# A mixture of experts with its less used experts in fours of 32 slots, and the long filters' spectra made between its steps

**Profile.** How to read it: one execution, slowest core, us unless ns; L and a number is a source line. 1 busy time by engine, 2 the same in 40 slices (tenths; PEclk the granted TensorE clock), 3 DMA queues, 4 the chain that set the end, 5 groups by cost and what they waited for, 6 DMA issues and landing times. The chain is left out here.

```text
span 1711.3 us, 18177 instructions
## 1 busy us (share of the span) xinstructions
PE 1462.9 (85%) x6234; PEld 819.5 (48%) x6234; DVE 882.2 (52%) x2004; ACT 320.0 (19%) x639; POOL 500.9 (29%) x540
## 2 busy tenths in 40 slices
PE   7999989999999999989999998584949493939376
PEld 6866646343434444348865778531414141414122
DVE  3987025232232323246125369988483939481844
ACT  3123313101111101030134011421212121221010
POOL 3000000000000000000000025777767767767673
PEclk9999998999999999999999999897979797969699
DMA  9739493999999999975220229999999999999996
GB/s 319 256 112 388 163 368 142 428 425 428 429 429 428 429 429 428 426 280 193 99 99 1 87 91 375 409 409 409 409 409 409 409 407 409 409 396 409 409 397 264
DMA packets 135278, 565.40 MB, mean 330 GB/s; under 512 B 11497, under 2 KB 17430, under 8 KB 122732
## 3 DMA queue, kind: packets, MB, share of 16 engines
q1 hardware_dynamic: 60588, 295.66, 43.2%
q0 software_dynamic: 74416, 268.84, 39.8%
q10 hardware_dynamic: 208, 0.09, 0.0%
HBM read 563.49 MB, written 1.06 MB: 330 GB/s over the span
## 5 line engine op out<-in xcount | busy, mean ns | idle before, releaser
L1016 PE MATMUL psum<-ring,arena 128*128 128x512 f32 x772 | 352.9, 613 | 170.4 <-DMA ring<-in_peer_v_dram,attnT 170.4
L409 PE MATMUL psum<-ring,arena 128*64 128x512 f32 (+1 forms) x1552 | 343.8, 594 | 1.4 <-DVE arena L1822 1.4
L2117 DVE CUSTOM_DVE_ANT_0 scratch<-ring,psum 128x1024 f32<-128x1024 f32 x216 | 260.0, 1220 | 160.5 <-DMA ring<-in_peer_u_dram,attnT 152.6
L1016 PEld LDWEIGHTS psum<-ring,arena 128*128 128x128 f32 x772 | 148.7, 196 | 371.8 <-issue 229.7
L1162 POOL DMA_INDIRECT dft<-in_peer_u_dram,attnT x10 | 9.5, 948 | 1002.9 <-DVE attnT L2087 998.7
L409 PE MATMUL psum<-actT,ring 128*128 128x256 f32 (+1 forms) x1424 | 259.7, 344 | 7.5 <-issue 3.9
L409 PEld LDWEIGHTS psum<-actT,ring 128*128 128x128 f32 x1424 | 232.8, 193 | 34.6 <-issue 11.5
L1162 POOL DMA_INDIRECT ring<-in_peer_v_dram,attnT x218 | 209.6, 962 | 71.6 <-issue 56.6
L1162 POOL DMA_INDIRECT ring<-in_peer_u_dram,attnT x216 | 203.7, 943 | 86.3 <-issue 48.4
L409 PEld LDWEIGHTS psum<-ring,arena 128*64 128x64 f32 (+1 forms) x1552 | 110.5, 137 | 219.3 <-issue 205.8
L1439 ACT ACTIVATE arena<-ident,attnT 128x128 f32<-128x128 f32 x226 | 85.8, 398 | 275.4 <-PE psum L1016 273.2
(11 more groups left out here) (390 smaller groups left out, 1426.1 us busy)
## 6 DMA issues: line engine op xcount, KB each, us to landing
ring<-in_w_gate_dram SPq DMA_DIRECT2D x32, 2048.0 KB, 12.2
ring<-in_w_up_dram SPq DMA_DIRECT2D x32, 2048.0 KB, 16.7
ring<-in_w_down_dram SPq DMA_DIRECT2D x32, 2048.0 KB, 14.3
ring<-in_w_in_dram SPq DMA_DIRECT2D x15, 2048.0 KB, 15.9
ring<-in_ada_w_dram SPq DMA_DIRECT2D x12, 2048.0 KB, 11.3
ring<-in_w_out_dram SPq DMA_DIRECT2D x4, 2048.0 KB, 8.0
ring<-in_peer_wq_dram SPq DMA_DIRECT2D x4, 2048.0 KB, 13.3
ring<-in_w_attn_out_dram SPq DMA_DIRECT2D x2, 2048.0 KB, 8.3
```

The costliest lines, as they stand in the source:

```text
L409: return nc.tensor.matmul(o, lhsT, rhs, start=(k == 0), stop=(k == n - 1))
L1016: last = nc.tensor.matmul(psum[:, 4 + 2 * t + n, :], diag[:, i, :], rowbufs[b][:, n * 512:(n + 1) * 512], start=first, stop=final)
L2117: V.tensor_tensor_reduce(dotjunk[:, i % junk, :], rowbufs[b], x, 1.0, 0.0, ALU.mult, ALU.add, dots[:, t, k:k + 1]).then_inc(ev("dotted"), 1)
```

**Old kernel.**

| what | value |
|---|---|
| time, median of 3 (lowest to highest) | 1716.63 us (1713.6 to 1717.77) |
| profiled execution: its time / its span | 1713.11 us / 1711.3 us |
| TensorE busy | 1462.9 us (85%) |
| VectorE busy | 882.2 us (52%) |
| ScalarE / GpSimd busy | 320.0 us / 500.9 us |
| read from HBM | 563.49 MB, 330 GB/s over the span |

**Reference program.**

```python
def hierarchical_moe(xn, w_group, b_group, w_expert, b_expert, w_gate, w_up, w_down):
...
    def run_block(args):
        tok, wt, e = args
        xb = xt[tok]
        hmid = jax.nn.silu(xb @ w_gate[e]) * (xb @ w_up[e])
        return (hmid @ w_down[e]) * wt[:, None].astype(xb.dtype)
...
def implicit_filters(L, w1, b1, w2, b2, w3, b3, w4, freq):
...
    k = jnp.concatenate([fwd, jnp.zeros_like(fwd[:1]), bwd[:0:-1]], axis=0)
    k = k / (jnp.sum(jnp.abs(k), axis=0, keepdims=True) + EPS)
    return jnp.fft.rfft(k, axis=0)
```

**Change tried.**

- The first four experts keep 64 slots. Of the others, those with more than 32 tokens ("hot") are placed behind them with 64 slots; the rest get 32 slots and are worked through in fours (`narrow_steps`): two pairs of experts are loaded and multiplied one after the other, but share one gather, one transpose of the weights' matrix and one `mix`. The order is made on VectorE from the counts, and SyncE reads the expert of every load from the second step's successor on from that list.
- The absolute sums (`filter_abs` with the absolute values), the spectra (`filter_spectra`) and their scaling (`filter_out`) leave the first stage and run between the experts' steps, ahead of the last four pairs.
- In the look-up layer `picks_of(2)` runs after `weigh(1)`, not ahead of `dots_of(1)`.

```diff
-STEPS = EXPERTS // 2
-MAXSTEPS = (EXPERTS + EXTRA) // 2
+NARROW = 32
+FIXED = 4
+MAXHOT = 2 * T // (NARROW + 1)
+PAIRS, MAXPAIRS = EXPERTS // 2, (EXPERTS + EXTRA) // 2
+LATE = 4
+MINWIDE, MAXWIDE = FIXED // 2, (FIXED + EXTRA + MAXHOT + 1) // 2
...
+        trips = sb("trips", [1, 3], I32)
...
-        absb = arena2[:, 2560:3584].rearrange("p (a c) -> p a c", a=2)
+        absb = actT[:, :, :].rearrange("p k t -> p (k t)").rearrange("p (a c) -> p a c", c=CH)
+        rnorm = kdup[:, :, :]
...
-            filter_abs(0)
             landed(place1, "o0")
             for g in range(2):
                 emptied(pe, f"yb{g}")
             for i in range(4):
                 out_unit(place1, "a", 0, yactT, i)
             ada_columns(0)
-            filter_abs(1)
-            pe.wait_ge(ev("tables_in"), 16 * 6)
-            filter_spectra(0)
-            filter_spectra(1)
+            pe.wait_ge(ev("stage_ready"), 2)
...
+            def both_narrow(bank_, lhs, slots, cols, nk, done, a):
+
+                for k in range(nk):
+                    for h in range(2):
+                        w = ring[:, slots + h, :].rearrange("p (k n) -> p k n", k=nk)
+                        r = slice(CAP * a + NARROW * h, CAP * a + NARROW * (h + 1))
+                        last = mm(psum[r, bank_, :], lhs[:, k, r], w[:, k, cols], k, nk)
+                last.then_inc(ev(done), 1)
...
-            with pe.Fori(0, n_iter) as i:
+            n_iter = pe.value_load(trips[0:1, 0:1], min_val=PAIRS, max_val=MAXPAIRS)
+            n_wide = pe.value_load(trips[0:1, 1:2], min_val=MINWIDE, max_val=MAXWIDE)
+
+            with pe.Fori(0, n_wide) as i:
...
+            def narrow_T(a):
+
+                r = slice(CAP * a, CAP * (a + 1))
+                for k in range(4):
+                    last = nc.tensor.transpose(psum[:, 2, k * BOTH + CAP * a:k * BOTH + CAP * (a + 1)], hcols[r, k, :], ident[r, r])
+                last.then_inc(ev("hidT_full"), 1)
+
+            def narrow_steps(lo, hi):
+
+                with pe.Fori(lo, hi, 2) as i:
+
+                    landed_both(0, i)
+                    pe.wait_ge(ev("rowsT_ready"), i + 1)
+                    pe.wait_ge(ev("mixed"), 4 * i + 1)
+                    both_narrow(3, xT, 0, slice(0, FF), KD, "gate_full", 0)
+                    landed_both(2, i)
+                    pe.wait_ge(ev("mixed"), 4 * i + 2)
+                    both_narrow(4, xT, 2, slice(0, FF), KD, "up_full", 0)
+                    pe.wait_ge(ev("pairx_ready"), 2 * i + 4)
+                    rows_T(0, 4)
+                    pe.wait_ge(ev("hid_ready"), i + 1)
+                    pe.wait_ge(ev("mixed"), 4 * i + 4)
+                    pe.sem_inc(pe_step, 1)
+                    narrow_T(0)
+                    landed_both(4, i)
+                    pe.wait_ge(ev("hidT_ready"), i + 1)
+                    for n in range(2):
+                        both_narrow(5 + n, hidT, 4, slice(n * 512, (n + 1) * 512), 4, f"down_full{n}", 0)
+                    landed_both(0, i + 1)
+                    both_narrow(3, xT, 0, slice(0, FF), KD, "gate_full", 1)
+                    landed_both(2, i + 1)
+                    both_narrow(4, xT, 2, slice(0, FF), KD, "up_full", 1)
+                    pe.wait_ge(ev("pairw_ready"), 2 * i + 4)
+                    pe.wait_ge(ev("mixed"), 4 * i + 3)
+                    pe.sem_inc(pe_step, 1)
+                    for t in range(NT):
+                        last = nc.tensor.transpose(psum[:, 7, t * P:(t + 1) * P], pairw[:, t, :], ident[:, :])
+                    last.then_inc(ev("pairT_full"), 2)
+                    rows_T(4, KD).then_inc(ev("rowsT_full"), 2)
+                    pe.wait_ge(ev("hid_ready"), i + 2)
+                    pe.sem_inc(pe_step, 1)
+                    narrow_T(1)
+                    landed_both(4, i + 1)
+                    pe.wait_ge(ev("hidT_ready"), i + 2)
+                    for n in range(2):
+                        both_narrow(5 + n, hidT, 4, slice(n * 512, (n + 1) * 512), 4, f"down_full{n}", 1)
+                    pe.wait_ge(ev("pairT_ready"), i + 2)
+                    for n in range(2):
+                        pe.wait_ge(ev(f"y_ready{n}"), i + 2)
+                        for t in range(NT):
+                            mm(psum[:, MIX_BANK[n, t], :], pairT[:, t * P:(t + 1) * P], yrow[:, n * 512:(n + 1) * 512], 0, 1) \
+                                .then_inc(ev("mix_full"), 1 if n or t else 5)
+
+            mid = pe.value_load(trips[0:1, 2:3], min_val=PAIRS - LATE, max_val=MAXPAIRS - LATE)
+            narrow_steps(n_wide, mid)
+            pe.wait_ge(ev("tables_in"), 16 * 6)
+            pe.wait_ge(ev("mixed"), mid * 4 + 4)
+            pe.wait_ge(ev("rowsT_ready"), mid + 1)
+            pe.sem_inc(pe_step, 1)
+            filter_spectra(0)
+            filter_abs(0)
+            filter_abs(1)
+            filter_spectra(1)
+            for b in range(8):
+                pe.wait_ge(bank_read[b], fills[b])
+            narrow_steps(mid, n_iter)
...
-            with sp.Fori(1, STEPS - 1) as i:
+            for i in range(1, FIXED // 2):
                 expert_step(i, (2 * i, 2 * i + 1))
-            sp.wait_ge(ev("trips_ready"), 1)
-            n_iter = sp.value_load(trips[0:1, 0:1], min_val=STEPS, max_val=MAXSTEPS)
-            with sp.Fori(STEPS - 1, n_iter) as i:
+            sp.wait_ge(ev("trips_ready"), 2)
+            n_iter = sp.value_load(trips[0:1, 0:1], min_val=PAIRS, max_val=MAXPAIRS)
+            with sp.Fori(FIXED // 2, n_iter) as i:
                 expert_step(i, [sp.value_load(elist[0:1, bass.ds(i * 2 + h, 1)], min_val=0, max_val=EXPERTS - 1) for h in range(2)])
...
-            n_iter = act.value_load(trips[0:1, 0:1], min_val=STEPS, max_val=MAXSTEPS)
-            with act.Fori(0, n_iter) as i:
+            n_iter = act.value_load(trips[0:1, 0:1], min_val=PAIRS, max_val=MAXPAIRS)
+            n_wide = act.value_load(trips[0:1, 1:2], min_val=MINWIDE, max_val=MAXWIDE)
+            with act.Fori(0, n_wide) as i:
...
+                nc.scalar.activation(silu[r, :], psum[r, 3, :], ACT.Silu).then_inc(ev("silu_ready"), 1)
...
+                with act.Fori(lo, hi, 2) as i:
+                    narrow_silu(0, i)
+                    narrow_hidden(0, i)
+                    narrow_silu(1, i)
+                    act.wait_ge(ev("pairT_full"), i + 2)
+                    nc.scalar.activation(pairT, psum[:, 7, 0:T], ACT.Copy).then_inc(ev("pairT_ready"), 2)
+                    narrow_hidden(1, i)
+                    act.wait_ge(ev("down_full0"), i + 2)
+                    nc.scalar.activation(yrow[:, 0:512], psum[0:BOTH, 5, :], ACT.Copy).then_inc(ev("y_ready0"), 2)
...
+            mid = act.value_load(trips[0:1, 2:3], min_val=PAIRS - LATE, max_val=MAXPAIRS - LATE)
+            narrow_steps(n_wide, mid)
+            narrow_steps(mid, n_iter)
...
-                if o:
-                    full(dve, "habs0")
-                for t in range(NT):
-                    f, g = filt[:, t, 2 * o, :], filt[:, t, 2 * o + 1, :]
-                    v(V.scalar_tensor_tensor(absb[:, t, :], f, -1.0, f, ALU.mult, ALU.max))
-                    v(V.scalar_tensor_tensor(rn, g, -1.0, g, ALU.mult, ALU.max))
-                    v(V.tensor_tensor(absb[:, t, :], absb[:, t, :], rn, ALU.add), "abs_ready")
...
+                total = rnorm[:, o, :]
+                last(V.tensor_scalar(total, full(dve, f"habs{o}"), EPS, None, ALU.add), f"habs{o}")
+                v(V.reciprocal(total, total))
                 for part in range(2):
                     full(dve, f"sp{o}{part}1")
                     for fr in range(NT):
-                        last(V.tensor_tensor(spec[:, o, part, fr, :], full(dve, f"sp{o}{part}{fr}"), rn, ALU.mult), f"sp{o}{part}{fr}")
+                        last(V.tensor_tensor(spec[:, o, part, fr, :], full(dve, f"sp{o}{part}{fr}"), total, ALU.mult), f"sp{o}{part}{fr}")
...
-            filter_out(0)
-            filter_out(1)
             v(V.tensor_copy(stat("dummy", 1), epscol[:, 0:1]), "stage_ready")
...
+            v(V.tensor_scalar(hot[:, FIXED:], cnt[:, FIXED:], float(NARROW), None, ALU.is_gt))
+            v_pair(V.tensor_copy(ext0, ext))
+            v_pair(V.tensor_copy(hot0, hot))
+            v_done()
...
+            n_extra, n_hot, after, np_, nw_, wn_ = (stat(nm, 1) for nm in ("n_extra", "n_hot", "after", "np", "nw", "wn"))
...
+            v(V.tensor_scalar(np_, n_extra, float(PAIRS), None, ALU.add))
...
+            v(V.tensor_scalar(n_extra, n_extra, 2.0, None, ALU.mult))
...
+            v(V.tensor_copy(trips[:, 1:2], nw_[0:1, :]), "trips_ready")
+            v(V.tensor_tensor(lead, hot_upto, hot0, ALU.subtract))
+            v(V.tensor_tensor(place, iota[:, 0:EXPERTS], lead, ALU.subtract))
+            v(V.tensor_scalar(place, place, after, None, ALU.add))
+            v(V.scalar_tensor_tensor(lead, lead, n_extra, place, ALU.add, ALU.subtract))
```

(173 more changed lines are left out.)

**Outcome.** The kernel now needs 1.6% more time.

The changed kernel takes 1741.39 us (median of 7, 1737.22 to 1742.15) against 1713.89 us (median of 8, 1710.5 to 1717.77): the ratio is 1.0155, 95% interval [1.014, 1.017]. It is slower by about 27 us.

A forecast was written before the change was run, and what follows sets the result against it. The prediction took the loads to bound the experts' stage: 7 us later there, 3 us won in the first stage, 3 us lost to the order, 1 us won by the picks. It forecast 1721 us, range 1704 to 1733.

The forecast's parts named there:

- the experts' stage: Expert steps: bound by loads, ending at 750 us with the filters' stop, against 743 before, or 7 us later.
- the pause between the experts' steps: Between expert steps: filters stop TensorE about 23 us; the ring holds one step, so the DMA then stands still.
- the balance of pause and fours: Experts' stage: about 14 us of standing DMA against an end at 736 instead of 743 us; 7 us later.
- The idle time: Loads during the filters' work: once the ring fills, the DMA stands still about 14 us, never regained.
- The gain of the fours: Experts' stage: narrow fours share one mix and one gather; without the filters it ends at 736 instead of 743 us.
- the bound by the loads: Experts' stage: from the first refill at 283 us, 15 loads of 29.4 us end at 724; last products add 12.
- The first stage: Before the experts: loses 13.90 us of spectra, but next weights land near 142 us, so only 3 us are gained.
- Making the order on VectorE: Ahead of the first gather: about 27 small VectorE operations added, about 3 us after slack.
- The moved picks: Look-up layer, picks run after `weigh(1)`: may give 1 us.
- The rival of the prediction: Experts' stage: TensorE limits, filters fit its slack, first stage gains more; about 1705 us; chance of faster 0.33.

**Why the prediction was wrong.**

The forecast was 1721 us, 4 us above the 1716.63 us known then, with a range to 1733 us; it was 1741.39 us. (The four terms of the forecast, 7 us less 3, plus 3, less 1, add up to 6 us and not to 4.) The direction and the main mechanism were right. What failed is the size of the largest term, the experts' stage: 7 us longer by the forecast, 18.9 us longer in the runs. In two smaller terms the lower clock of an idling TensorE was left out, and one of these came out with the wrong sign.

- **Main cause, right in kind: the pause between the experts' steps starves the loads.** The weights of the experts pass through a ring of six slots of 2 MB, which holds just one step. The prediction said that the DMA would therefore stand still while TensorE makes spectra and VectorE scales them. It did: the pause lasted 24.8 us, from the last load issued before it to the first behind it 37.3 us passed, and the DMA idled 19.8 us of them. With the filters' work put back into the first stage, and the fours kept, the experts' stage took 464.6 us instead of 485.5, and the kernel 1718.39 us instead of 1741.39. The pause set ahead of the last ten pairs of experts instead of the last four took 1742.9 us, so later pairs win nothing back where the loads set the pace.
- **The step that failed: the balance of pause and fours.** The prediction set 14 us of idle DMA against 7 us won by the fours (four experts of 32 slots that share one gather and one `mix`), 7 us net. In the runs the pause cost 20.9 us and the fours won 2.0, 18.9 us net.
- **The idle time was put at 14 us and was 20.** The prediction gives no working for its 14. In the trace the pause was 24.8 us, not the 23 it named; the loads issued before it filled about the first 14.8 us; then came 9.0 us of the first products behind the pause, which have to read their slots before a load may follow (they ran at a granted clock of 0.77), and about 0.9 us from that load's issue until the DMA moved anything: 24.8 - 14.8 + 9.0 + 0.9 is 20 us.
- **The gain of the fours was put at 7 us and was 2.** With the fours alone the stage took 464.6 us instead of 466.6. What was mis-sized is the bound by the loads, 15 loads of 29.4 us from the first refill and 12 us of products, 460 us in all; the stage stayed 4.6 us above it. By the DMA's rate in each stretch of that run (an estimate), the refill began about 1 us later behind the first product than assumed, the loads took about 2 us longer, and the products behind the last load about 2 us longer. Against loads of 29.4 us a step, TensorE's steps of 29.15 us left hardly anything to win: in the fours TensorE waited up to 2.8 us for gate and up pieces, as forecast.
- **The first stage: 3 us sooner were forecast, 3.7 us later were measured** (5.5 us less the 1.8 us that differ between executions). That the spectra only filled a wait for the next weights was right, even more than thought: put back, they leave a wait of 0.32 us, so there was next to nothing to win. What was left out is the clock. TensorE idled and fell to a granted clock of 0.50, so the output products took 16.81 us instead of 14.05 and let go of their ring slot later, and the next product took 8.95 instead of 7.05. Products whose results nobody reads, put in the same places, kept the clock at 1.00 and brought back 3.3 us. The Trainium skill, "TensorE: Matmul & The Clock Gate", section "HAM oscillation — how this bites in real kernels", describes products that start at the lower clock after a wait for a load; the trace agrees for the product of 8.95 us, which had waited 13.67 us for its weights, while the output products had waited 3.27 us for ScalarE.
- **Making the order on VectorE was put at 3 us and cost 5.6.** As a delay the 3 us came out, in part by luck: the first gather began 2.8 us later, counted from the products before it that count each expert's tokens. VectorE's work from the counts to the gather's matrix grew by 6.3 us (6.6 to 12.9); 2.6 us of this were slack, and 1.0 us came back because the counting products ran faster than in the kernel before, where the granted clock was 0.50. The other 2.8 us were left out, and they are the clock again: TensorE idled 5.87 us, and the same gather took 6.52 us at a granted clock of 0.59 instead of 3.73 us at 1.00.
- **The moved picks** were put at 1 us; all behind the experts took 2.2 us less. In the three other runs that keep that move it was 1.1, 1.6 and 3.9 us less than the 968.5 us of the kernel before, and without it, in the run that moved only the filters' work, 968.5 us again. It was not tried by itself.
- **The rival of the prediction, that TensorE is the real limit and its slack takes up the filters, fell**: with the pause ahead of the last ten pairs TensorE idled 12% of the stretch from 600 to 700 us, and still the pause was not made up for.

**What to carry to other kernels.**

In a stage that streams weights, work put between the steps stops the loads once the ring is full: one block of 25 us behind a ring of one step's weights cost 20.9 us here. Smaller blocks spread over the steps, or a deeper ring, were not tried. Before moving work out of a stage, look at what it hid: an engine that filled a wait gains little by the work's removal, and TensorE can lose its clock over it. Where the compute and the loads of a stage lie within 1%, as here, a shorter compute step buys mostly slack (2.0 us in this stage), so decide first what the slack is for and whether it fits.

**What the runs showed of the hardware.**

- Loads of 2 MB pieces ran at 428 or 429 GB/s in each stretch of 100 us from 400 to 700 us, in the kernel before with TensorE busy 100% and with the fours alone with TensorE busy 88 to 90%. The Trainium skill, "DMA: Bandwidth & Descriptors", section "Where 436 GB/s comes from", gives a ceiling of 435 GB/s for the ports into on-chip memory; the trace agrees, 2% below it. The same section says that for transfers from HBM the HBM side, about 358 GB/s, binds; with this one core at work it did not.
- Useless products kept the granted clock of TensorE at 1.00 where it had fallen to 0.50, and in this kernel's first stage that was worth 3.3 us.
